# A hybrid encoder layer on eight cores: written-out order of the first two groups, eight banks ahead of the scores, zero products in long waits, last projection in two parts

## What was changed

- The tables for the first groups go, and so does the interleaving of groups 0 and 1: their order is written out as one list, EARLY. From group 2 on the tables remain, LATENT, POOLING and PROJECT with other shares.
- Until the first score the PE events go round all eight PSUM banks, then round three as before.
- ScalarE's queue loads the first tile of x. SyncE no longer waits for the first half of `wlat` ahead of the second tile, and the rotary tables come later in its queue. The weights are issued at `load` events of their own; one half of `wo` is issued far later.
- Ahead of fifteen early events PE does extra products of a zero tile, 2 to 10 each and 60 in all, 512 columns each, into the bank that the event then overwrites.
- In the last group's projection the first six of eight terms (pooling, and the first two heads) are issued ahead of the last heads' transposes, for all four banks. The last two terms follow. The sum goes into the tiles of x that are still in `xt`, and squares, root, scaling and stores are done by halves, on ScalarE, GpSimd and VectorE.

```diff
+EARLY = """
+    sq0 gb0 load0 sq1 gb2 xs0 xs1 gb1 sq2 xtr0 rot0 xs2 load1 cn0 xtr1 lat0 xs3 xtr2 sq3 lat1 ctr0 cn1 rot1 sq4
+    xs4 lat2 xtr3 ctr1 load2 cn2 sq5 lat3 v00 wa0 ctr2 xtr4 wa1 qr00 sq6 xs5 v02 cn3 lat4 qr01 cn4 xtr5 load3 qa00
+    xs6 lat5 ctr3 ctr4 ga10 xtr6 qr10 qa10 sq7 lat6 qr11 qa11 load4 ga00 sq8 ga01 cn5 qa01 ctr5 cn6 load6 ctr6
+    ga11 v01 qr20 xs7 pg01 v20 qa20 v21 v11 qr21 sc000 v12 pim pi00 pi01 pg00 xtr7 xs8 sq9 win00 win01 ao00 xtr8
+    lat7 pv000 win02 mean00 sc010 lat8 sc100 pv010 pi10 cn7 win03 ctr7 pi11 ctr8 mean01 cn8 ao01 pm00 xs9 pm01
+    qa31 pg11 qr30 qa21 v10 v32 v30 qa30 ot0 win10 pv100 win11 sc101 op000 op001 v31 pv101 load5 pg10 win12 win13
+    mean10 sc110 ao10 ssq0 op010 v22 sq10 mean11 op011 pv110 qr31 pm10 ssq1 sc111 pm11 fin0 xs10 fin1"""
+
+HOT = {
+    ("xtr", 0): 10, ("v", 0, 0): 4, ("ctr", 1): 8, ("xtr", 6): 2, ("ctr", 0): 4, ("lat", 6): 6, ("lat", 5): 6,
+    ("xtr", 1): 4, ("xtr", 4): 4, ("qa", 0, 0): 2, ("lat", 0): 2, ("lat", 1): 2, ("v", 1, 0): 2, ("xtr", 3): 2,
+    ("ctr", 2): 2}
...
-    ev = in_order([(at, first(k)) for k, at in FIRST.items()])
-    late = []
-    for p in range(NP):
+    ev = [event_of(name) for name in EARLY.split()]
+    late = [("pv", (1, 1, 1)), ("ao", 1, 1)]
+    for p in range(2, NP):
         ev += [("ga", p, 0)] + late + [("ga", p, 1), ("pg", p, 0), ("pg", p, 1)]
...
-    ev += late
-    ev += in_order(project(NP - 1))
...
+    ev.insert(ev.index(("sc", steps[-3])), ("lot", 0))
+
+    ev += [("lop", 0, 0)] + late + [("lop", 0, 1), ("lop", 1, 0), ("lop", 1, 1), ("lot", 1)]
+    ev += [("add", i, hf) for i in range(2) for hf in range(2)] + [("last", 0), ("last", 1)]
...
-            ring[e] = (len(ring) % NB, len(ring) // NB + 1)
...
+            b = len(ring) % (NB if ("scores",) in ring else 8)
...
+                    if ev in HOT:
+                        if first("hot"):
+                            e.wait_ge(s_hot, 1)
+                        for _ in range(HOT[ev]):
+                            e.matmul(bank[:, 0:512], lhsT=hot[:, 0:128], rhs=hot[:, :], start=True, stop=True)
...
+                    for c in range(6):
+                        src = (poT[(NP - 1) % 2][:, c] if c < 4 else aoT[(NP - 1) % 2][:, c - 4])[:, 128 * i:128 * i + 128]
+                        e.matmul(bank[:, 0:512], lhsT=src, rhs=wo[:, c, 512 * hf:512 * hf + 512], start=(c == 0),
+                                 stop=False, skip_group_check=True)
...
+                    for c in (6, 7):
+                        ins = e.matmul(gbank[b][:, 0:512], lhsT=aoT[(NP - 1) % 2][:, c - 4, 128 * i:128 * i + 128],
+                                       rhs=wo[:, c, 512 * hf:512 * hf + 512], start=False, stop=(c == 7),
+                                       skip_group_check=True)
+                    ins.then_inc(filled[b], 1)
...
+            e.dma_start(out=xt[1][:, :], in_=x_d[0:128, :]).then_inc(d_xt[1], 16)
...
+                    half = xt[i][:, 512 * hf:512 * hf + 512]
+                    e.wait_ge(filled[b], n)
+                    e.tensor_tensor(out=half, in0=gbank[b][:, 0:512], in1=half, op=ALU.add).then_inc(emptied[b], 1)
...
-            x_load(1)
+            x_load(2)
             e.dma_start(out=rotm[0:NMETA, :], in_=rotm_d).then_inc(d_rotm, 16)
-            e.wait_ge(d_wlat, 16)
-            x_load(2)
-            rot_load(0)
```

More of the change, by code:

```diff
@@ new lines, with event_of @@
+HOT = {
+    ("xtr", 0): 10, ("v", 0, 0): 4, ("ctr", 1): 8, ("xtr", 6): 2, ("ctr", 0): 4, ("lat", 6): 6, ("lat", 5): 6,
+    ("xtr", 1): 4, ("xtr", 4): 4, ("qa", 0, 0): 2, ("lat", 0): 2, ("lat", 1): 2, ("v", 1, 0): 2, ("xtr", 3): 2,
+    ("ctr", 2): 2}
+def event_of(name):
+    kind = name.rstrip("0123456789")
+    digits = name[len(kind):]
+    if kind in ("sc", "pv"):
+        return kind, tuple(int(d) for d in digits)
+    if kind in ("qa", "qr", "v", "ga", "pi", "pg", "win", "mean", "pm", "ao", "op"):
+        return (kind,) + tuple(int(d) for d in digits)
+    return (kind, int(digits)) if digits else (kind,)
@@ L81, in latents @@
             "qa0": ("qa", p, 0), "qa1": ("qa", p, 1), "v0": ("v", p, 0), "v1": ("v", p, 1), "v2": ("v", p, 2)}
-    table = LATENT_0 if p == AHEAD else LATENT_1 if p == AHEAD + 1 else LATENT
-    return [(at, what[k]) for k, at in table.items() if what[k][0] not in ("sq", "xs") or what[k][1] <= NT]
+    return [(at, what[k]) for k, at in LATENT.items() if what[k][0] not in ("sq", "xs") or what[k][1] <= NT]
 def pooling(p):
-    return [(at, (k[:-1], p, int(k[-1]))) for k, at in (POOLING_0 if p == 0 else POOLING_1 if p == 1 else POOLING).items()]
+    return [(at, (k[:-1], p, int(k[-1]))) for k, at in POOLING.items()]
 def project(p):
     out = []
-    for k, at in (PROJECT if p else PROJECT_1).items():
+    for k, at in PROJECT.items():
         if k == "ot":
@@ L112, in schedule @@
 def schedule():
[L114 to L119, removed]
-    ev = in_order([(at, first(k)) for k, at in FIRST.items()])
-    late = []
-    for p in range(NP):
-        ev += [("ga", p, 0)] + late + [("ga", p, 1), ("pg", p, 0), ("pg", p, 1)]
[L125 to L129, removed]
+    ev = [event_of(name) for name in EARLY.split()]
+    late = [("pv", (1, 1, 1)), ("ao", 1, 1)]
+    for p in range(2, NP):
+        ev += [("ga", p, 0)] + late + [("ga", p, 1), ("pg", p, 0), ("pg", p, 1)]
+        beside = pooling(p) + project(p - 1)
         if p + AHEAD < NP:
@@ L152, in schedule @@
         late = [("pv", steps[-1]), ("ao", p, 1)]
-    ev += late
-    ev += in_order(project(NP - 1))
-    for k in ("sq", "xs", "xtr", "lat", "cn", "ctr", "qr", "win", "mean", "pm", "ssq", "fin", "op"):
+    ev.insert(ev.index(("sc", steps[-3])), ("lot", 0))
+    ev += [("lop", 0, 0)] + late + [("lop", 0, 1), ("lop", 1, 0), ("lop", 1, 1), ("lot", 1)]
+    ev += [("add", i, hf) for i in range(2) for hf in range(2)] + [("last", 0), ("last", 1)]
+    for k in ("sq", "xs", "xtr", "lat", "cn", "ctr", "qr", "win", "mean", "pm", "ssq", "fin", "op", "sc", "pv", "ao"):
         mine = [e for e in ev if e[0] == k]
         assert mine == sorted(mine), k
+    at = {e: i for i, e in enumerate(ev)}
+    for p in range(NP):
+        for e in [("ga", p, 0), ("ga", p, 1), ("pi", p, 0), ("pg", p, 0)]:
+            assert at["lat", 2 * p + 2] < at[e], e
+        assert at["pi", p, 0] < at["pi", p, 1] < at["win", p, 0]
+        if p + 3 < NP:
+            for k in ("ga", "pi", "pg"):
+                assert max(at[k, p, 0], at[k, p, 1]) < at["xtr", 2 * p + 7], k
+            assert at["sc", (p, 1, p)] < min(at["qa", p + 3, 0], at["qa", p + 3, 1], at["qr", p + 3, 0])
+            assert at["pv", (p, 1, p)] < at["v", p + 3, 2]
+        if p + 2 < NP:
+            for k in ("qa", "qr"):
+                assert max(at[k, p, 0], at[k, p, 1]) < at["ctr", 2 * p + 5], k
+    assert at["lat", 0] < at["pim",] < at["pi", 0, 0]
     return ev
@@ L203, in build_nc @@
             step_no[e[1]] = len(step_no)
+    ring, fills = {}, [0] * 8
+    for e in plan:
+        if e[0] in ON_PE:
+            assert e not in ring, e
+            b = len(ring) % (NB if ("scores",) in ring else 8)
+            if e == ("lop", 1, 1):
+                b = NB + (2 * len(step_no) + 0) % 3
+            elif e == ("lot", 1):
+                b = NB + (2 * len(step_no) - 2) % 3
+            fills[b] += 1
+            ring[e] = (b, fills[b])
+        elif e[0] == "sc" and ("scores",) not in ring:
+            ring["scores",] = tuple(fills)
+    early = ring["scores",]
     squares, n_sq = {}, 0
@@ L212, in build_nc @@
     xr_order = [e[1] for e in plan if e[0] == "fin"]
-    assert xr_order == list(range(NT))
+    assert xr_order == list(range(NT - 2))
     with ExitStack() as es:
@@ L219, in build_nc @@
         banks = [es.enter_context(nc.psum_tensor("bank%d" % i, [128, 512], F32)) for i in range(8)]
-        sbank, obank, gbank = banks[0:3], banks[3:5], banks[5:8]
+        sbank, obank, gbank = banks[0:3], banks[3:5], banks[5:8] + banks[0:5]
         def unit_bf(b):
@@ L304, in build_nc @@
              "wqr", "wv", "wp"))
-        filled = [sem("filled%d" % b) for b in range(NB)]
-        emptied = [sem("emptied%d" % b) for b in range(NB)]
-        s_cst, s_kz, s_ones, s_pz = sem("s_cst"), sem("s_kz"), sem("s_ones"), sem("s_pz")
+        filled = [sem("filled%d" % b) for b in range(8)]
+        emptied = [sem("emptied%d" % b) for b in range(8)]
+        s_cst, s_kz, s_ones, s_pz, s_hot = sem("s_cst"), sem("s_kz"), sem("s_ones"), sem("s_pz"), sem("s_hot")
         s_ident, s_orow, s_gfin, s_kab = sem("s_ident"), sem("s_orow"), sem("s_gfin"), sem("s_kab")
@@ L508, in pe @@
                     ins.then_inc(filled[b], 1)
+                elif kind == "lot":
+                    hp = ev[1]
+                    if hp:
+                        e.wait_ge(s_ex, 2 * len(step_no) - 1)
+                    e.wait_ge(s_ao, 8 * (NP - 1) + 4 * hp + 4)
+                    for k in range(4):
+                        ins = e.transpose(out=unit_bf(b)[:, k, :],
```

(120 more changed lines are left out.)

49 lines of the change are left out of this document (17 added, 32 removed), and 6 rows, old and new, of the table FIRST.

## The program it belongs to

```python
h = jnp.concatenate([meta, x], axis=1)              # 16 meta tokens, then 2048 tokens of 1024
u = rmsnorm(h, norm_g) @ w_in
pool_in, pool_gate, c_q, c_kv, k_r, attn_gate = jnp.split(u, SPLIT_POINTS, axis=-1)
# windows 2/4/8/16: trailing mean minus token, a 128x128 map for each group, a scale
pool_out = jax.nn.silu(pool_gate) * pool_mixer(pool_in, pool_w, pool_scale)
q = (rmsnorm(c_q, q_norm_g) @ w_q_b).reshape(B, L, 4, 128 + 64)
kv = (rmsnorm(c_kv, kv_norm_g) @ w_kv_b).reshape(B, L, 4, 128 + 128)
# rotary parts of q and k_r; a query sees the keys of its chunk of 64 and of all before it
attn = mla_attention(q_nope, q_rope, k_nope, k_rope, v, chunk_id).reshape(B, L, 512)
attn_out = jax.nn.silu(attn_gate) * attn
h = h + jnp.concatenate([pool_out, attn_out], axis=-1) @ w_out
out = rmsnorm(h, final_norm_g)[:, 16:]
```

## The kernel as it stood

| what | before |
|---|---|
| time, median of 3 runs | 376.05 us (375.35 to 376.21) |
| time of the profiled execution | 375.75 us |
| span of its slowest core (core 5) | 374.0 us |
| spans of the eight cores | 369.5 to 374.0 us |
| TensorE matmul busy | 328.9 us (88%) |
| VectorE busy | 216.2 us (58%) |
| ScalarE busy | 209.0 us (56%) |
| GpSimd busy | 72.2 us (19%) |
| mean granted TensorE clock of core 5 | 0.953 |
| chain that ended last, by engine | PE 73%, issue 7%, DVE 5%, DMA 5%, ACT 4%, POOL 3% |

### Profiler output for the unedited kernel

The page is one execution under the profiler, slowest core; times in us unless marked ns, Lnnn a source line. Parts: engine busy times, 40 slices in busy tenths (PEclk is TensorE's granted clock), DMA queues, the critical chain, the costliest instruction groups (busy, mean ns, idle before and its releaser), DMA issues.

```text
span 374.0 us, 8702 instructions; the slowest of 8 cores (369.5 to 374.0 us)
## 1 busy us (share of the span) xinstructions
PE 328.9 (88%) x2778; PEld 209.2 (56%) x2778; DVE 216.2 (58%) x453; ACT 209.0 (56%) x462; POOL 72.2 (19%) x128
## 2 busy tenths in 40 slices
PE   5256889678997999999999999999999999999790
PEld 1123347444854775685668566855677557755440
DVE  0226572396199849965884687455774346335644
ACT  4266434942764495478567756666556555655500
POOL 3266120210072114023211310102010001000102
PEclk9997769968999999999999999999999999999987
DMA  6999999642030451063016100510024003300132
GB/s 96 215 254 183 220 196 194 187 143 91 0 114 0 157 171 56 2 188 139 2 32 238 58 2 4 169 58 1 4 81 146 2 1 114 114 2 2 58 112 112
DMA packets 11053, 36.62 MB, mean 98 GB/s; under 512 B 1377, under 2 KB 1905, under 8 KB 11010
## 3 DMA queue, kind: packets, MB, share of 16 engines
q1 hardware_dynamic: 8562, 28.99, 23.6%
q0 software_dynamic: 2448, 7.08, 12.5%
HBM read 34.75 MB, written 8.39 MB: 115 GB/s over the span
## 4 chain that ended last, share of the span: by engine, by line
PE 73%; issue 7%; DVE 5%; DMA 5%; ACT 4%; POOL 3%; SPq 0%; DVEq 0%; POOLq 0%; ACTq 0%
PE bank L506 14%; PE bank L474 13%; PE bank L554 8%; PE bank L531 8%; PE bank L456 8%; PE bank L398 6%; PE bank L536 6%; DMA xt<-x 3%; DMA wlat<-w_lat 2%; PE bank L427 2%; PE bank L438 2%; PE bank L449 1%; PE bank L484 1%; PE bank L492 1%; PE bank L406 1%
## 5 line engine op out<-in xcount | busy, mean ns | idle before, releaser
L668 ACT ACTIVATE pTb<-bank 128x512 bf16<-128x512 f32 x112 | 60.9, 597 | 36.7 <-PE bank L536 36.6
L888 POOL TENSOR_SCALAR stat<-stat 128x1 f32<-128x1 f32 (+1 forms) x33 | 16.5, 501 | 251.2 <-DVE junk L866 160.4
L531 PE MATMUL bank<-qa,keys 128*128 128x256 bf16 (+1 forms) x320 | 46.2, 264 | 1.3
L554 PE MATMUL bank<-Vaug,pTb 128*128 128x129 bf16 x512 | 44.0, 221 | 1.2 <-ACT pTd L678 1.0
L554 PEld LDWEIGHTS bank<-Vaug,pTb 128*128 128x128 bf16 x512 | 32.8, 98 | 13.0 <-issue 7.3
L708 DVE SCALAR_TENSOR_TENSOR xs<-xt,stat,gin 128x1024 bf16<-128x1024 f32 (+1 forms) x17 | 21.7, 1282 | 31.1 <-POOL stat L891 31.1
L858 DVE TENSOR_TENSOR y<-bank,y 128x512 f32<-128x512 f32 x32 | 21.9, 688 | 28.4 <-PE bank L506 28.4
L531 PEld LDWEIGHTS bank<-qa,keys 128*128 128x128 bf16 x320 | 28.0, 99 | 11.6 <-issue 4.8
L506 PE MATMUL bank<-wo,poT 128*128 128x512 bf16 x128 | 33.8, 388 | 0.0
L506 PE MATMUL bank<-wo,aoT 128*128 128x512 bf16 x128 | 33.4, 384 | 0.0
L398 PE MATMUL bank<-wlat,xnT 128*128 128x448 bf16 x128 | 30.9, 392 | 1.3 <-ACT pin L648 0.9
(11 more groups left out here) (103 smaller groups left out, 528.5 us busy)
## 6 DMA issues: line engine op xcount, KB each, us to landing
xt<-x SPq DMA_DIRECT2D x16, 512.0 KB, 8.9
y<-x SPq DMA_DIRECT2D x16, 512.0 KB, 4.3
out<-y SPq DMA_DIRECT2D x16, 512.0 KB, 4.4
rot<-rot_t SPq DMA_DIRECT2D x8, 384.0 KB, 7.0
wo<-w_o POOLq DMA_DIRECT2D x4, 512.0 KB, 20.9
wag<-w_ag POOLq DMA_DIRECT2D x2, 512.0 KB, 11.2
wpg<-w_pg POOLq DMA_DIRECT2D x2, 512.0 KB, 17.7
wpi<-w_pi POOLq DMA_DIRECT2D x2, 512.0 KB, 21.5
```

Of the source, the lines that this page charges most:

```text
L531: e.matmul(s_bank(st, h)[:, cols], lhsT=keys[:, 0, which], rhs=of(qn[h]), start=(k == 0), stop=False, skip_group_check=True)
L554: ins = e.matmul(o_ap(p, hp, h, i, 0, 129), lhsT=pt[:, 256 * k + 128 * i:256 * k + 128 * i + 128], rhs=Vaug[:, 2 * d + k, 2 * hp + h, 0:12 ...
L668: e.activation(out=pt[:, :], in_=s[:, 0:512], func=AF.Exp, scale=SCALE).then_inc(s_ex, 1)
```

## On the chip

Run time went down by 4.7%.

| | before | after |
|---|---|---|
| time, median | 375.70 us (375.27 to 376.21) | 357.53 us (355.22 to 360.51) |
| ratio to before | | 0.9525 (0.949 to 0.956) |
| span of the slowest core in the profile | 374.0 us (core 5) | 355.3 us (core 1) |
| median core of the profile | 371.9 us | 352.0 us |
| TensorE matmul busy, slowest core | 328.9 us, 2778 products | 328.5 us, 2838 products |

The change is faster by 4.75%, 17.8 us. It scatters less than the time, which is that of the slowest core. A few executions in which one die was disturbed are left out.

What follows compares the result with a forecast made beforehand. The prediction took TensorE's instruction stream to bound most of the span, with the change acting at the start and behind the last attention. It summed 376 - 10 - 7 = 359 us, with a range of 349 to 369 us.

Steps and rivals of the forecast that it cites:

- 10 us from the start: Start of the kernel, where TensorE waits for data: 5 us from earlier loading and another 5 us from idling and clock.
- 7 us from the end: Behind the last attention: 4 us from products hidden in TensorE's idling and 3 us from halved steps behind the last product.
- the first tile of x is loaded for 11.2 us, and its product comes at 28.7 us, 8 us sooner with the change: Start: issuing that load at the outset brings the first full tile's latent product some 8 us sooner; 5 us counted.
- banks, order and zero products together give 5 us: 30 to 40 and 80 to 90 us: about half of 4.6 us of idling goes, plus part of the clock's cost.
- The way feared for a slower kernel: Start: 60 zero products fill no real waits, push everything back 15.5 us; about 384 us. Chance of slower by over 0.2%: 0.05.
- products that no longer need the last heads hide in the wait: 4 us: After the last attention: 24 of 32 products (6.2 us) partly hidden in 3.5 us of idling, plus a higher clock; 4 us.
- halved square and scaling, and an earlier root: 3 us: Behind the last product: square and 1.28 us scaling done by halves, the 1.13 us GpSimd step follows sooner; 3 us.
- Counting the tables of groups 2 to 7 as nothing: Groups 2 to 7: their other tables were counted as giving nothing.

## Review

### Why the prediction was right, and where its terms were off

The forecast was 359 us, as 10 us from the start and 7 us from the end; measured were 357.5 us. The direction and the two places of the gain were right. That the sum came so near is in part luck: the start gave 4.9 us more than forecast and the end 2.1 us less.

**Main cause.** The written-out order of the first two groups, with the new tables and the places of the weight loads in it, is the largest part. Alone it takes the kernel from 375.4 us down by 10.0 us (ratio 0.9733); taken out of the changed kernel alone it costs 8.6 us (0.9754 instead of 0.9525). Next come the loads of x (5.3 us when undone alone) and the new end (4.5 us). Eight banks are worth 1.3 us of time, within the intervals, and 2.9 us of a median core. The zero products are worth nothing that could be measured (0.4 us). Undone one by one the five give 25 us of median core against 19.1 us in all, so these prices do not add up. Most of the surplus lies among the four parts beside the order: undone singly they cost 14.1 us of median core, undone together 9.4 us. The last score product starts at 340.2 us with the old loads of x alone, and at 338.2 us with the old loads, three banks and no zero products. Whether the eight banks or the zero products cost something once x is late was not separated.

**How the order pays.** All of it behind the first score product: with the order alone that product starts 1.2 us later than before, and the last one 10.5 us sooner. About 7 us more of the work (an estimate from the columns of the products at 2.4 GHz) now stands ahead of the first score, with no more idling there. In the account of the whole span most of the gain is the speed of the products: the same 2778 products keep TensorE busy 320.3 us instead of 328.9 us, while idling falls by 2.5 us only. The granted clock in 80 to 90 us is 1.00 instead of 0.67. In that stretch before, eight products of 512 columns took 3.37 us, as for 1.2 GHz; in the changed kernel eight of that size take 1.9 us. TensorE had been busy 6.0 us of the ten ahead of it before, and 7.9 us with the new order. The Trainium skill, "TensorE: Matmul & The Clock Gate", Part 1, says that "the default state is throttled, and activity releases the throttle", with 1.2 and 2.4 GHz as its two levels. By that rule an order with fewer waits gets its clock back by itself, and the traces agree. That the fewer waits are the cause of the higher clock is argued from this; no run changed the clock by itself. Nor is a shorter busy time a gain wherever it falls, as the zero products show below.

**The start, forecast 10 us, measured 14.85 us** (start of the last score product, median of the cores).
- The step "the first tile of x is loaded for 11.2 us, and its product comes at 28.7 us, 8 us sooner with the change" was a misreading. The load of the first tile was issued at 2.28 us already. The load of 11.2 us, from 11.39 us on, was that of the third full tile, and the product at 28.7 us that of the second. The first tile's product came at 21.05 us and moved by 2.5 us; the second's moved by 6.7 us. The 5 us counted for it came out all the same (5.3 us when the old loads of x are put back alone), but by another way: the weights are issued behind the tiles' statistics, and with the old loads of x one of them (`wag`) was issued 5.2 us later. With the loads, the banks and the zero products all undone, the last score product starts only 4.3 us later.
- The step "banks, order and zero products together give 5 us" failed in size. The order alone gives 10 us of time, and moves the start of the last score product by 10.5 us. The forecast took half of the idling of two stretches and a guess for the clock, where the busy time of the same products was shorter by 8.6 us.
- The way feared for a slower kernel, 60 zero products that push everything back by 15.5 us, did not come about. They take 17.1 us of TensorE on a median core, but without them the time is the same: they sit in waits, and they shorten the other products by 6.6 us. It is no gain, since TensorE waits for data there anyway.

**The end, forecast 7 us, measured 4.9 us.**
- The step "products that no longer need the last heads hide in the wait: 4 us" was right and slightly small. From the end of the last attention product to the end of the last projection product it took 11.5 us before and 6.7 us after, 4.8 us less.
- The step "halved square and scaling, and an earlier root: 3 us" failed: nothing was gained. Behind the last product of TensorE the span goes on for 8.7 us before, 8.7 us after, and 8.7 us in the changed kernel with its old end. The last eight products fill four banks within 1.9 us, so four half sums queue on VectorE for 2.48 us, four squares on ScalarE, and GpSimd's root of the last tile starts only when that of the tile before is done, at 349.7 us. The largest share is that of the sums and squares: the last square is done 2.8 us behind the last product, where the whole square before was done 2.2 us behind it. The scaling by halves (0.75 us instead of 1.28 us) gives back no more than that. The smaller steps were counted for one tile, and the change put two tiles' steps there.

**The rest.** Counting the tables of groups 2 to 7 as nothing agrees with TensorE's busy time of 209.0 and 208.5 us in the 210 us from 130 us on, though no run had the new tables alone. The median core gained 19.1 us and the time, that of the slowest core, 17.8 us.

### What to carry to other kernels

Where a tensor engine waits at the start, ask first which later work could be put into that wait. Here such an order paid twice, in idle time and in the clock of the products around it, and the second part is read as the busy time of an unchanged set of products. Filling waits with zero products was worth nothing here, as the engine waited for data afterwards; compare the span and not the clock. And when products are moved ahead so that the last ones finish together, count the steps behind them as a queue of all tiles that now end at once, not as the chain of one tile.

### What the runs showed of the hardware that was not expected

- After an idle stretch TensorE ran at the lower level in places where the granted clock's column shows none of it. Before, after 6.05 us of idling, the eight 448-column products at 17.96 us took 3.16 us, 395 ns each, while the column reads 1.00 for 10 to 20 us. In the changed kernel they took 1.68 us, 210 ns each, under the same 1.00. The length of products that are in both kernels says more than the column.
- A fuller TensorE did not end sooner: 17.1 us of zero products on a median core, with the useful ones 6.6 us shorter, left that core at 352.2 us against 352.3 us without them.
